# Compression weights read during the down layer, and the first two key/value units taken tile by tile, in a conditioned decoder trunk

## The chip, the cores and the metric

The kernel runs on all eight cores of one Trainium2 chip. Each core computes its own 64 prompt tokens and one of eight sample groups of 4 tokens, and repeats for itself what it needs of the whole prompt. No core waits for another inside the program. The metric is the device time of the slowest core in microseconds (us); lower is better.

## The reference

One decoder layer over 512 prompt tokens and 8 x 4 sample tokens, width 1024, in fp32:

```python
h = x + 0.5 * gate1 * swiglu(modulate(rms_norm(x)))
u = modulate(rms_norm(h))
q, kv_c, kv_s, kv_w, gates, conv_parts, merge = split(u @ w_in)
A = nsa_attend(q, compress_kv(kv_c, pe, w1, w2), selected(kv_s), window(kv_w))
h = h + gate2 * ((sig(gA) * (A @ w_nsa_out) + sig(gB) * conv) @ w_out)
h = h + 0.5 * gate3 * swiglu(modulate(rms_norm(h)))
y = rms_norm(h)
```

`compress_kv` is a small MLP over blocks of 32 rows: a first layer `w1` (2 x 1 MB, one part for keys, one for values), a position term `pe` through the same `w1`, a GELU, and a second layer `w2`. It is applied to cached rows (sample) and to the new rows (prompt).

## The kernel before, in words

Every fp32 product is made of three matmuls in a reduced fp32 format: a weight is split into a high part (on ACT, an `ACT.Copy`) and a low part (on DVE, a subtraction), and so are the activations. The order on each engine is written out by hand; semaphores join the engines.

**First feed-forward.** All 516 columns (512 prompt, 4 sample) are computed on every core: `gate_units` (gate and value, by a Strassen scheme, `strassen` at L1980) and then the down layer, 8 outputs of 4 weight units each (`unit`, matmuls at L1931, units 0 to 31). For unit u, SP reads the weights (`load`, L682, four buffers), ACT splits them when PE is two units behind (`split`, L894), DVE makes the low part (`lo`, L1286). After the fourth unit of an output m DVE adds the result to `h` (`residual(m)`, L1360 to L1364) and POOL squares and sums it (L774, L776).

**Modulation inside the down layer.** DVE also sums 24 tiles of the conditioning weights `w_ada` there (`add_tile`, L1267 and L1269, two instructions a tile). `SUM_AT` says after which unit each tile stands; SP reads tiles three ahead (L694, four places). PE sums them over partitions in three groups (`ada_sum`, L1891; `ada_turn`, L1901).

**Late weights.** All later weights are 121 pieces of 512 KB, numbered v, read by SP in order (`late_load`, L714) into landing places (`_places`), split by ACT (`late_split`, L914) and DVE (`late_lo`, L1304). v 0 to 3 are read during the down layer (units 10, 14, 18, 22), the rest behind the wait for its end. A place is read again once its last piece was used (`l_used`). SP's queue is in order, so a piece that waits holds all behind it.

**Norm between the stages.** At the end of the down layer SP reads `w1` (L737, L738) and `w2` (L739), then v 4 and on. PE runs `ada_sum(G_NORM)`, then `norm_sum(1)` (one-column matmuls, L1958 on POOL's sums and L1962 on ACT's square of the last tile, L919), `ada_turn`, and, when DVE (`inv_root`, L1309 to L1318) and ACT (a square root behind a table load, L921) have made the factors, `norm_spread` (L1971). Then DVE scales the 8 tiles of `h` (L1327 to L1332), ACT modulates and rounds them (L939, L933), DVE makes their low parts (L1353, `u_lo`). In `norm(1)` ACT and DVE also split v 0.

**Compression and keys/values.** PE goes on with `cached_layer` (64 instructions, L2107), which waits for `w1`, then `position_bias` (L2083), then six `kv_unit`s (48 records each, L2073) over v 0 to 5, with `position_total` (L2091) behind unit 2 and `prompt_layer` (L2128) behind unit 4. POOL gathers cached rows meanwhile (L807), and after `prompt_layer` reads the bias tables (L818 to L827) and adds a mask to them (L838, L841).

**Own tokens.** From v 6 on PE multiplies the core's own 70 or 68 columns with streamed weights (`own_unit`, L2217 to L2219), with attention jobs in between by a plan (`PLAN`).

Of the kernel before, what the change touches and what calls it, by code (L numbers as in the profile page):

```python
# [77 lines left out]
for x_ in range(N_SUM):  # L78
    SUM_AT.setdefault(2 + x_ * 30 // N_SUM, []).append(x_)
# [29 lines left out]
LS, FIRST = 8, 3  # L109
# [41 lines left out]
OPENS = {20: range(10, 13), 62: range(13, 17), 68: range(17, 19)}  # L151
LR = 19
# [3 lines left out]
def _places():  # L156
    free = [(p, None) for p in range(10)]
    for v in range(V_END):
        if v in OPENS:
            free = [(p, None) for p in OPENS[v]] + free  # L160
        place, earlier = free.pop(0)
        PLACE.append(place)
        EARLIER.append(earlier)
        free.append((place, v))
# [3 lines left out]
LOADS = [PLACE[:v].count(PLACE[v]) for v in range(V_END)]  # L168

# [101 lines left out]
def build(nc, d):  # L271

    with ExitStack() as ctx:
# [60 lines left out]
        raw_l_lo = at("raw_l_lo", 5 * SET, [P, 4, 1024], F32R)  # L334
        Fsb = at("Fsb", o_hx, [NH, LF])
# [8 lines left out]
        o_mix = [o_hx]  # L344
        uh2 = place(o_mix, "uh2", [P, KD, T], F32R)
        ul2 = place(o_mix, "ul2", [P, KD, T], F32R)
        u_end = o_mix[0]
        wh_l = place(o_mix, "wh_l", [P, 2, 1024], F32R)
        wl_l = place(o_mix, "wl_l", [P, 2, 1024], F32R)
# [6 lines left out]
        w1 = place(o_mix, "w1", [P, 2, 16, P])  # L356
# [29 lines left out]
        o_own = [o_hx]  # L386
# [98 lines left out]
        SUM_BANK = (0, 4)  # L485
        RINV_SLOT = (1, 1)
        NORM_TILE = [0, P, 2 * P, 3 * P, T - P]
        def ada_columns(g):
# [81 lines left out]
        def landing(v, lo=False):  # L570
# [6 lines left out]
            for first, n, places in ((0, 4, (raw_l, raw_l_lo)), (4, 2, (raw_e, raw_e_lo)), (11, 2, (raw_h, raw_h_lo)),  # L577
                                     (13, 4, (raw_b, raw_b_lo)), (17, 2, (raw_v, raw_v_lo))):
# [51 lines left out]
        s_ready, t_made, t_hi, t_lo = sem("s_ready"), sem("t_made"), sem("t_hi"), sem("t_lo")  # L630
        psum_free, silu_ready, hid_hi, hid_lo = sem("psum_free"), sem("silu_ready"), sem("hid_hi"), sem("hid_lo")
# [3 lines left out]
        land_in = [sem(f"land_in{i}") for i in range(8)] + ada_first_in + x_in + [cond_in]  # L635
# [30 lines left out]
        def _(e):  # L666
# [29 lines left out]
            def late_load(v):  # L696
# [3 lines left out]
                elif x == 4:  # L700
                    e.wait_ge(unit_used, U_END)
                elif 6 <= x < 10:
# [20 lines left out]
            for u in range(4 * KD):  # L723
# [9 lines left out]
                if u >= 8 and u % 4 == 2 and u < 24:  # L733
                    late_load((u - 8) // 4)

            e.wait_ge(unit_used, U_END)
            e.dma_start(w1[:, 0, :, :], d["w1"][:, 0]).then_inc(w1_first_in, 16)  # L737
            e.dma_start(w1[:, 1, :, :], d["w1"][:, 1]).then_inc(comp_in, 16)  # L738
            e.dma_start(w2[:, :, :], d["w2"]).then_inc(comp_in, 16)  # L739
            for v in range(4, V_END):  # L740
# [1767 lines left out]
```

## Time and profile before

| what | value |
|---|---|
| time of 3 runs, median (range) | 718.83 us (718.40 to 720.39) |
| the profiled execution: time, span of the slowest core | 718.8 us, 717.0 us |
| spans of the eight cores | 706.9 to 717.0 us |
| busy on the slowest core: PE, DVE, ACT, POOL | 94%, 76%, 50%, 13% |
| chain that ended last: PE, DVE, DMA, issue, ACT | 79%, 7%, 6%, 3%, 3% |
| HBM read, mean rate | 144.93 MB, 204 GB/s |

A busy share is an average over stages with different limits, so the stages are read one by one. Times in the views count from the start of the core's span. PEclk is the granted share of TensorE's clock (1.00 is 2.4 GHz, 0.50 is 1.2 GHz). "issue" is time in which an engine waited for nothing that the profile shows. An arrow names what ended the idle time before an instruction.

### The profile page before, as it was taken

The page shows a single profiled execution, that of the slowest core. Times are in us where ns is not written, and L with a number is a line of the kernel's source. Part 1 is how long each engine was busy: PE and PEld are TensorE (multiplying, and loading weights), DVE is VectorE, ACT ScalarE, POOL GpSimd, SP SyncE. Part 2 cuts the span into 40 slices and gives each one's busy share as a digit, 9 for nine tenths or more (in the row PEclk, how much of TensorE's full clock was granted, in tenths as well). Part 3 has the DMA queues.
Part 4 walks back from the last instruction along what each step waited for, and adds up shares of the span by engine and source line. Part 5 has one row for each costly group of instructions (what it writes and reads, how often), then busy time and mean ns, then how long its engine had stood idle before and what let it go on. Part 6 is the DMA issues. An engine that isn't in the chain of part 4 may idle for free.

```text
span 717.0 us, 12104 instructions; the slowest of 8 cores (706.9 to 717.0 us)
## 1 busy us (share of the span) xinstructions
PE 670.4 (94%) x4731; PEld 552.4 (77%) x4731; DVE 542.2 (76%) x868; ACT 359.0 (50%) x594; POOL 95.9 (13%) x104
## 2 busy tenths in 40 slices
PE   3859999999999999999999998899799999899996
PEld 0339988888899999999999997897446665566654
DVE  2446987777788999768688798256888669899985
ACT  2056555554455665621121218033567866787772
POOL 4243000000000000022112224616032000000000
PEclk9959999999999999999999998999799999899998
DMA  8963377877523333476767508248979999999990
GB/s 259 333 215 112 92 250 243 265 254 249 176 86 93 118 118 104 112 227 199 246 198 246 180 24 278 74 122 211 299 198 158 210 250 317 341 315 332 336 304 17
DMA packets 39072, 146.26 MB, mean 204 GB/s; under 512 B 5343, under 2 KB 5983, under 8 KB 35416
## 3 DMA queue, kind: packets, MB, share of 16 engines
q1 hardware_dynamic: 36592, 140.07, 63.3%
q0 software_dynamic: 1904, 4.89, 2.9%
q8 instruction: 38, 0.62, 0.4%
q10 hardware_dynamic: 520, 0.53, 0.3%
q14 instruction: 18, 0.15, 0.1%
HBM read 144.93 MB, written 1.07 MB: 204 GB/s over the span
## 4 chain that ended last, share of the span: by engine, by line
PE 79%; DVE 7%; DMA 6%; issue 3%; ACT 3%; SPq 0%; POOL 0%; DVEq 0%; ACTq 0%
PE PS L1980 28%; PE PS L1931 16%; PE PS L2217 7%; PE PS L2218 7%; PE PS L2219 6%; PE PS L2073 5%; DMA ada<-in_w_ada 4%; PE PS L1880 3%; PE PS L2107 1%; DMA raw<-in_w_dn 1%; DMA w<-in_w 1%; DVE raw_lo L1304 1%; DVE raw_l_lo L1304 1%; PE PS L2323 1%; PE PS L2307 1%
## 5 line engine op out<-in xcount | busy, mean ns | idle before, releaser
L1980 PE MATMUL PS<-X,wh 128*128 128x258 f32 x1120 | 204.6, 284 | 0.2 <-DVE wl L1370 0.2
L1980 PEld LDWEIGHTS PS<-X,wh 128*128 128x128 f32 x1120 | 173.2, 189 | 12.9 <-issue 7.9
L1980 PE MATMUL PS<-X,wl 128*128 128x258 f32 x560 | 158.2, 283 | 0.0
L1980 PEld LDWEIGHTS PS<-X,wl 128*128 128x128 f32 x560 | 105.7, 189 | 0.0
L894 ACT ACTIVATE wh<-raw 128x640 fp32r<-128x640 f32 (+2 forms) x34 | 27.7, 815 | 110.9 <-PE PS L1931 90.4
L1931 PE MATMUL PS<-hl,wh 128*128 128x258 f32 x352 | 71.1, 283 | 0.0
L959 ACT ACTIVATE wh<-S 128x512 fp32r<-128x512 f32 x80 | 50.3, 628 | 31.9 <-DVE S L1388 19.7
L1370 DVE TENSOR_TENSOR wl<-S,wh 128x512 fp32r<-128x512 f32 x80 | 55.0, 688 | 13.2 <-ACT wh L959 12.6
L774 POOL TENSOR_TENSOR sq<-h 128x516 f32<-128x516 f32 x11 | 15.0, 1364 | 342.2 <-DVE h L1364 332.4
L1931 PEld LDWEIGHTS PS<-hl,wh 128*128 128x128 f32 x352 | 54.6, 190 | 0.0
L1286 DVE TENSOR_TENSOR wl<-raw,wh 128x768 fp32r<-128x768 f32 (+2 forms) x35 | 32.8, 939 | 28.1 <-ACT wh L894 28.0
L1931 PE MATMUL PS<-X,wh 128*128 128x258 f32 x272 | 52.6, 284 | 0.3 <-DVE wl L1286 0.3
L959 ACT ACTIVATE wh<-raw 128x512 fp32r<-128x512 f32 x60 | 37.7, 628 | 28.2 <-PE PS L1980 28.2
L1931 PE MATMUL PS<-X,wl 128*128 128x258 f32 x240 | 48.4, 283 | 0.0
L1370 DVE TENSOR_TENSOR wl<-raw,wh 128x512 fp32r<-128x512 f32 x60 | 41.2, 688 | 6.5 <-ACT wh L959 6.1
L1269 DVE SCALAR_TENSOR_TENSOR acc_s<-ada_l,csil,acc_s 128x1024 f32<-128x1024 f32 x28 | 42.0, 1540 | 0.1
L1880 PE MATMUL PS<-ada,csil 128*32 128x512 f32 x192 | 29.4, 696 | 13.4 <-DMA page_rows<-in_page_rows 7.5
L1931 PEld LDWEIGHTS PS<-X,wh 128*128 128x128 f32 x272 | 41.1, 190 | 1.0 <-DVE wl L1286 0.6
L967 ACT ACTIVATE tmp<-PS 128x258 f32<-128x258 f32 x60 | 23.2, 387 | 30.2 <-PE PS L1980 29.9
L1931 PEld LDWEIGHTS PS<-X,wl 128*128 128x128 f32 x240 | 37.2, 189 | 0.0
L1388 DVE TENSOR_TENSOR S<-raw 128x512 f32<-128x512 f32 x40 | 27.4, 686 | 12.1 <-DMA raw<-in_w_gu 12.0
L1931 PE MATMUL PS<-h_ring,wh 128*128 128x258 f32 x112 | 22.7, 284 | 0.0
(554 smaller groups left out, 1476.2 us busy)
## 6 DMA issues: line engine op xcount, KB each, us to landing
ada<-in_w_ada SPq DMA_DIRECT2D x24, 1024.0 KB, 8.0
raw<-in_w_gu SPq DMA_DIRECT2D x44, 512.0 KB, 5.4
raw_l<-in_w_late SPq DMA_DIRECT2D x32, 512.0 KB, 10.9
raw<-in_w_late SPq DMA_DIRECT2D x31, 512.0 KB
ada_l<-in_w_ada SPq DMA_DIRECT2D x24, 512.0 KB, 5.1
raw_e<-in_w_late SPq DMA_DIRECT2D x16, 512.0 KB, 12.5
raw_h<-in_w_late SPq DMA_DIRECT2D x14, 512.0 KB, 10.6
raw_b<-in_w_late SPq DMA_DIRECT2D x14, 512.0 KB, 11.0
```

Source lines behind the costliest of these rows:

```text
L894: e.activation(wh[:, u % SPLITS, 0:n, :], raw[:, u % RAWS, 0:n, :], ACT.Copy).then_inc(hi_ready, 1)
L959: ins = e.activation(half_slot(wh, ug, q), operand(ug, i, j), ACT.Copy)
L1269: ins = e.scalar_tensor_tensor(out=o, in0=w, scalar=scalar, in1=o, op0=ALU.mult, op1=ALU.add)
L1286: e.tensor_tensor(wl[:, u % SPLITS, 0:n, :], raw[:, u % RAWS, 0:n, :], f(wh[:, u % SPLITS, 0:n, :]), ALU.subtract).then_inc(lo_ready, 1)
L1370: ins = e.tensor_tensor(half_slot(wl, ug, q), operand(ug, i, j), f(half_slot(wh, ug, q)), ALU.subtract)
L1880: ins = mm(PS[32 * q:32 * q + 32, ADA_BANK[g], 0:n], csil[:, k, :], w[:, n * q:n * q + n], start=(k == 0), stop=(k == KD - 1), skip_group_ ...
L1931: ins = mm(o[:, a, :], w[:, u % SPLITS, k, :], x(k0 + k, a), start=(first and k == 0 and w is wh and x is xh), stop=(last and k == n - 1 a ...
L1980: ins = mm(triple(i, PASS_BANK[j]), w[:, k, :], X[:, s, which, k, :], start=(j in (A11, A12, S1) and k == 0 and w is wh_ and which == 0), ...
L2073: ins = mm(o[:, a, :], w[:, k, :], x[:, k, HT * a:HT * a + HT], start=(k == 0 and w is wh_ and x is uh2), stop=(k == KD - 1 and w is wl_))
L2217: mm(o, xh[:, k0 + k, 0:rows], wh_[:, x, :], start=(k0 + k == 0), stop=False)
L2218: mm(o, xl[:, k0 + k, 0:rows], wh_[:, x, :], start=False, stop=False)
L2219: ins = mm(o, xh[:, k0 + k, 0:rows], wl_[:, x, :], start=False, stop=(k == nk - 1 and name not in ("out0a", "out1a")))
```

## The change

`w1` is split in two tiles. Its value part `w1b` is read after unit 18 of the down layer, its key part `w1a` after unit 22, into landing places 2 and 3; only v 0 and 1 are still read there. v 2 and 3 go behind the down layer's end, into two new places (`ONCE`, 19 and 20) that are used once; places 2 and 3 open for v 12 and 13, after `prompt_layer` (`prep_ready`). The 24 `w_ada` tiles stand after units 2 to 26 (before: 2 to 30), so their groups are taken by PE after units 11 and 20 (before: 12 and 22).

At the end of the down layer ACT and DVE split v 0 and 1 ahead of the norm, in the places of units 30 and 31. `norm_sum(1)` stands ahead of `ada_sum(G_NORM)`; ACT squares the last tile in two halves, the first when DVE has added the first half. DVE takes `keep_part(G_NORM)` behind `inv_root`, where `late_lo(0)` stood. PE then runs `norm_spread`, `ada_turn`, `cached_layer`, the new `two_kv_units` (key/value units 0 and 1 tile by tile, 96 records), `position_bias`, and units 2 to 5 as before. `uh2`, `ul2` and the tiles `wh_l`, `wl_l` change places in memory.

```diff
@@ -79 +79 @@
-    SUM_AT.setdefault(2 + x_ * 30 // N_SUM, []).append(x_)
+    SUM_AT.setdefault(2 + x_ * 26 // N_SUM, []).append(x_)
@@ -109 +109 @@
-LS, FIRST = 8, 3
+LS, FIRST, EARLY = 8, 3, 2
@@ -151,2 +151,2 @@
-OPENS = {20: range(10, 13), 62: range(13, 17), 68: range(17, 19)}
-LR = 19
+OPENS = {12: range(2, 3), 13: range(3, 4), 20: range(10, 13), 62: range(13, 17), 68: range(17, 19)}
+LR, ONCE = 21, (19, 20)
@@ -157 +157 @@
-    free = [(p, None) for p in range(10)]
+    free = [(p, None) for p in (0, 1, *ONCE, 4, 5, 6, 7, 8, 9)]
@@ -164 +164,2 @@
-        free.append((place, v))
+        if place not in ONCE:
+            free.append((place, v))
@@ -170,0 +172,3 @@
+FIRST_USES = [0] * 8 + [1] * 12 + [3]
@@ -334,0 +339 @@
+        w1a = at("w1a", 5 * SET + 2 * 4096, [P, 16, P])
@@ -344,0 +350,4 @@
+        wh_l = place(o_mix, "wh_l", [P, 2, 1024], F32R)
+        wl_l = place(o_mix, "wl_l", [P, 2, 1024], F32R)
+        u_at = o_mix[0]
@@ -348,2 +356,0 @@
-        wh_l = place(o_mix, "wh_l", [P, 2, 1024], F32R)
-        wl_l = place(o_mix, "wl_l", [P, 2, 1024], F32R)
@@ -356 +363,5 @@
-        w1 = place(o_mix, "w1", [P, 2, 16, P])
+        raw_o = at("raw_o", o_mix[0], [P, 2, 1024])
+        raw_o_lo = at("raw_o_lo", o_mix[0], [P, 2, 1024], F32R)
+        o_mix[0] += 2 * 4096
+        w1b = place(o_mix, "w1b", [P, 16, P])
@@ -386 +397 @@
-        o_own = [o_hx]
+        o_own = [u_at]
@@ -485,2 +496,2 @@
-        SUM_BANK = (0, 4)
-        RINV_SLOT = (1, 1)
+        SUM_BANK = (0, 0)
+        RINV_SLOT = (1, 3)
...
@@ -578 +592 @@
-                                     (13, 4, (raw_b, raw_b_lo)), (17, 2, (raw_v, raw_v_lo))):
+                                     (13, 4, (raw_b, raw_b_lo)), (17, 2, (raw_v, raw_v_lo)), (19, 2, (raw_o, raw_o_lo))):
@@ -630,0 +645 @@
+        last_half = sem("last_half")
@@ -635 +650,2 @@
-        land_in = [sem(f"land_in{i}") for i in range(8)] + ada_first_in + x_in + [cond_in]
+        land_in = ([sem(f"land_in{i}") for i in range(8)] + ada_first_in + x_in + [cond_in]
+                   + [vec_in, consts_in])
@@ -700 +716 @@
-                elif x == 4:
+                elif x in ONCE:
@@ -701,0 +718,2 @@
+                elif x in (2, 3):
+                    e.wait_ge(prep_ready, 1)
@@ -733,2 +751,6 @@
-                if u >= 8 and u % 4 == 2 and u < 24:
-                    late_load((u - 8) // 4)
+                if u in (10, 14):
+                    late_load((u - 10) // 4)
+                elif u == 18:
+                    e.dma_start(w1b[:, :, :], d["w1"][:, 1]).then_inc(comp_in, 16)
+                elif u == 22:
+                    e.dma_start(w1a[:, :, :], d["w1"][:, 0]).then_inc(w1_first_in, 16)
@@ -737,2 +758,0 @@
-            e.dma_start(w1[:, 0, :, :], d["w1"][:, 0]).then_inc(w1_first_in, 16)
-            e.dma_start(w1[:, 1, :, :], d["w1"][:, 1]).then_inc(comp_in, 16)
@@ -740 +760 @@
-            for v in range(4, V_END):
+            for v in range(2, V_END):
@@ -909 +929 @@
-                e.wait_ge(land_in[PLACE[v]], 16 * (LOADS[v] + 1 + (PLACE[v] >= 8)))
+                e.wait_ge(land_in[PLACE[v]], 16 * (LOADS[v] + 1 + FIRST_USES[PLACE[v]]))
@@ -913 +933 @@
-                    e.wait_ge(unit_used, U_END)
+                    e.wait_ge(unit_used, U_END - 3 if v < EARLY else U_END)
@@ -917,0 +938,2 @@
+                    e.wait_ge(last_half, 1)
+                    e.activation(rinv[:, 0:HT], h[:, KD - 1, 0:HT], ACT.Square).then_inc(sq_last, 1)
@@ -919 +941 @@
-                    e.activation(rinv[:, :], h[:, KD - 1, :], ACT.Square).then_inc(sq_last, 1)
+                    e.activation(rinv[:, HT:T], h[:, KD - 1, HT:T], ACT.Square).then_inc(sq_last, 1)
@@ -925,2 +946,0 @@
-                else:
-                    late_split(0)
@@ -1049,0 +1070,2 @@
+            for v in range(EARLY):
+                late_split(v)
@@ -1051 +1073 @@
-            for v in range(1, FIRST):
+            for v in range(EARLY, FIRST):
@@ -1336 +1358 @@
-                    late_lo(0)
+                    keep_part(G_NORM)
@@ -1360,2 +1382,4 @@
-                e.scalar_tensor_tensor(out=ht[:, 0:HT], in0=o[:, 0, :], scalar=gm[:, 0:1], in1=ht[:, 0:HT],
-                                       op0=ALU.mult, op1=ALU.add)
+                ins = e.scalar_tensor_tensor(out=ht[:, 0:HT], in0=o[:, 0, :], scalar=gm[:, 0:1], in1=ht[:, 0:HT],
+                                             op0=ALU.mult, op1=ALU.add)
+                if m == KD - 1:
+                    ins.then_inc(last_half, 1)
@@ -1558,0 +1583,2 @@
+                if u >= 4 * KD - EARLY:
+                    late_lo(u - (4 * KD - EARLY))
@@ -1562 +1587,0 @@
-            keep_part(G_NORM)
@@ -1565 +1590 @@
-            for v in range(1, FIRST):
+            for v in range(EARLY, FIRST):
@@ -1955,0 +1981,2 @@
+                if n:
+                    e.wait_ge(psum_free, O_DN1 + KD - 1)
@@ -1961,0 +1989,2 @@
+                    if n and t == 2:
+                        e.wait_ge(sq_last, 3)
@@ -2056 +2084,0 @@
-            ada_sum(G_NORM)
@@ -2058 +2086,2 @@
-            ada_turn(G_NORM)
+            ada_sum(G_NORM)
+            e.wait_ge(ada_copied, G_NORM)
@@ -2059,0 +2089,2 @@
+            ada_turn(G_NORM)
@@ -2060,0 +2092,15 @@
+            def two_kv_units():
+                for k in range(KD):
+                    e.wait_ge(u_lo, KD + k + 1)
+                    for j in range(2):
+                        if k == 0:
+                            e.wait_ge(l_lo, j + 1)
+                            e.wait_ge(psum_free, O_DN1 + KD - 1 + j)
+                        wh_, wl_ = (split_place(x, j).rearrange("p (k m) -> p k m", k=KD) for x in range(2))
+                        for w, x in ((wh_, uh2), (wh_, ul2), (wl_, uh2)):
+                            for a in range(2):
+                                ins = mm(out2(j)[:, a, :], w[:, k, :], x[:, k, HT * a:HT * a + HT],
+                                         start=(k == 0 and w is wh_ and x is uh2), stop=(k == KD - 1 and w is wl_))
+                        if k == KD - 1:
+                            ins.then_inc(l_used, 1)
@@ -2069,2 +2114,0 @@
-                    if j == 0:
-                        e.wait_ge(u_lo, KD + k + 1)
@@ -2079,0 +2124 @@
+                e.wait_ge(nt_ready, 2 * KD)
...
@@ -2098 +2142,0 @@
-                e.wait_ge(ms_ready, 2)
...
@@ -2129 +2173 @@
-                                 chp[:, lp, c, :, :].rearrange("p g n -> p (g n)"), w1[:, c, lp:16:8, :],
+                                 chp[:, lp, c, :, :].rearrange("p g n -> p (g n)"), w1_of(c)[:, lp:16:8, :],
@@ -2168,0 +2213 @@
+            two_kv_units()
@@ -2170 +2215 @@
-            for j in range(N_KV):
+            for j in range(2, N_KV):
```

## Rows read from the trace of the kernel before

**Rows 1.** Spans and granted clock of two of the eight cores.
```profile
core 0: 714.0 us, clock 0.971
...
core 3: 717.0 us, clock 0.969
```
**Rows 2.** The chain that ended last on core 3, around the norm: start us, us, what.
```profile
404.26 23.17 PE PS L1931 x192
...
427.45 7.32 DMA w<-in_w
...
434.90 9.72 PE PS L2107 x64
```
**Rows 3.** Stages: us, PE, PEld, DVE, ACT, POOL busy, PEclk, DMA share, GB/s.
```profile
492.00:510.00 18.00, 12.88 (x78) 8.48 (x78) 16.54 (x20) 10.16 (x12) 7.89 (x5) 0.85 0.85 253
...
616.00:660.00 44.00, 44.00 (x199) 26.49 (x199) 39.52 (x45) 34.82 (x46) 0.00 (x0) 0.99 1.00 330
```
**Rows 4.** Timeline of PE on core 3: start us, us, instruction, count, idle before.
```profile
427.55 1.07 PE L1891 MATMUL PS<-acc_s,cst 128*32 128x256 f32 x16
428.55 1.28 PE L1958 MATMUL PS<-ones,ssq 128*128 128x1 f32 x10
...
432.33 1.48 PE L1971 MATMUL PS<-rinv,ones 128*128 128x258 f32 x4 [1.11 <-DVE rinv L1314]
...
452.83 0.50 PE L2073 MATMUL PS<-uh,wh_l 128*128 128x258 f32 x2 [0.58 <-issue]
...
461.76 0.40 PE L2073 MATMUL PS<-uh,wl_l 128*128 128x258 f32 x2
...
467.77 0.50 PE L2091 MATMUL PS<-cst,part 128*128 128x1 f32 x4
...
479.86 3.67 PE L2128 MATMUL PS<-w,chp 128*64 128x256 f32 x32
```
**Rows 5.** Timeline of DVE on core 3, norm stretch.
```profile
431.05 0.17 DVE L1309 TENSOR_SCALAR root<-PS 128x5 f32<-128x5 f32 x1 [1.94 <-PE PS L1962]
...
432.52 1.22 DVE L1304 TENSOR_TENSOR raw_l_lo<-raw_l,wh_l 128x1024 fp32r<-128x1024 f32 x1
433.65 0.41 DVE L1327 TENSOR_TENSOR tmp<-h,PS 128x258 f32<-128x258 f32 x1
...
444.08 1.36 DVE L1353 TENSOR_TENSOR ul<-sg,uh 128x516 fp32r<-128x516 f32 x2 [0.53 <-ACT uh L933]
```
**Rows 6.** Timeline of ACT on core 3, norm stretch.
```profile
429.14 1.28 ACT L921 ACT_TABLE_LOAD   x1
```
**Rows 7.** Core 3, first part of the cached layer, columns as in rows 3.
```profile
434.90:439.60 4.70, 4.70 (x22) 4.70 (x23) 4.23 (x8) 4.67 (x8) 1.91 (x6) 0.50 0.99 267
```
**Rows 8.** Timeline of PE on core 0.
```profile
435.28 9.84 PE L2107 MATMUL PS<-ch,w 128*128 128x128 f32 x64 [1.11 <-DMA w<-in_w]
...
476.88 3.67 PE L2128 MATMUL PS<-w,chp 128*64 128x256 f32 x32
```
**Rows 9.** Timeline of PE on core 5.
```profile
430.61 8.52 PE L2107 MATMUL PS<-ch,w 128*128 128x128 f32 x64
```
**Rows 10.** Timeline of DVE on core 3, one output of the down layer.
```profile
330.91 2.48 DVE L1269 SCALAR_TENSOR_TENSOR acc_s<-ada_l,csil,acc_s 128x1024 f32<-128x1024 f32 x2
333.30 0.48 DVE L1360 SCALAR_TENSOR_TENSOR h<-PS,mods,h 128x258 f32<-128x258 f32 x1
...
334.27 0.83 DVE L1286 TENSOR_TENSOR wl<-raw,wh 128x640 fp32r<-128x640 f32 x1
335.02 4.31 DVE L1269 SCALAR_TENSOR_TENSOR acc_s<-ada_l,csil,acc_s 128x1024 f32<-128x1024 f32 x2
```
**Rows 11.** DMA issues of the page: times issued, KB each, median us to landing.
```profile
raw<-in_w_dn SPq DMA_DIRECT2D x16, 384.0 KB, 6.6
```
**Rows 12.** Timeline of POOL on core 3, behind the prompt's compression layer.
```profile
483.85 1.35 POOL L818 DMA_DIRECT2D bp<-scr_F  x2 [15.65 <-PE PS L2128]
...
495.19 5.50 POOL L841 TENSOR_TENSOR bp<-bp,bmask 128x2048 f32<-128x2048 f32 x1
```

More of the change, by code:

```diff
@@ L344, in build @@
         o_mix = [o_hx]
+        wh_l = place(o_mix, "wh_l", [P, 2, 1024], F32R)
+        wl_l = place(o_mix, "wl_l", [P, 2, 1024], F32R)
+        u_at = o_mix[0]
+        assert u_at - o_hx <= DOWN_K[1][0] * T * 4 * 2 and EARLY * 4096 <= DOWN_K[0][1] * T * 4
         uh2 = place(o_mix, "uh2", [P, KD, T], F32R)
@@ L355, in build @@
         bias_start = o_mix[0]
-        w1 = place(o_mix, "w1", [P, 2, 16, P])
+        raw_o = at("raw_o", o_mix[0], [P, 2, 1024])
+        raw_o_lo = at("raw_o_lo", o_mix[0], [P, 2, 1024], F32R)
+        o_mix[0] += 2 * 4096
+        assert o_mix[0] - 4096 * 2 >= o_tail - 4096 * 2 and o_mix[0] >= o_first
+        w1b = place(o_mix, "w1b", [P, 16, P])
         w1_end = o_mix[0]
@@ L484, in build, with w1_of @@
         ADA_BANK = (7, 6, 7, 6, 7, 5)
-        SUM_BANK = (0, 4)
-        RINV_SLOT = (1, 1)
+        SUM_BANK = (0, 0)
+        RINV_SLOT = (1, 3)
         NORM_TILE = [0, P, 2 * P, 3 * P, T - P]
+        def w1_of(c):
+            return (w1a, w1b)[c]
         def ada_columns(g):
@@ L2055, in _ @@
                         ada_turn(SUM_TAKEN[u - 3])
+            norm_sum(1)
             ada_sum(G_NORM)
-            norm_sum(1)
+            e.wait_ge(ada_copied, G_NORM)
+            norm_spread(1)
             ada_turn(G_NORM)
-            norm_spread(1)
+            def two_kv_units():
[12 more added lines that the diff above has]
+                            ins.then_inc(l_used, 1)
             def kv_unit(j):
@@ L2083, in position_bias @@
                         ins = mm(PS[32 * q:32 * q + 32, 6, P * c:P * c + P],
-                                 vec[:, V_PE + 16 * c + kt:V_PE + 16 * c + kt + 32], w1[:, c, kt, :],
+                                 vec[:, V_PE + 16 * c + kt:V_PE + 16 * c + kt + 32], w1_of(c)[:, kt, :],
                                  start=kt < 4, stop=kt >= 12, skip_group_check=True)
@@ L2106, in cached_layer @@
                         c0 = 2 * P * c + 1 - m
-                        ins = mm(PS[:, 4, c0:c0 + P].rearrange("p (g j n) -> p g j n", g=2, j=NPG), w1[:, c, x, :],
+                        ins = mm(PS[:, 4, c0:c0 + P].rearrange("p (g j n) -> p g j n", g=2, j=NPG), w1_of(c)[:, x, :],
                                  ch[:, :, lp, c, :, :].rearrange("p j g n -> p g j n"),
```

## The prediction

> **What bounds the kernel now.** I read four views in this order. The view of the cores says whose time counts: core 3 with 717.0 us, core 0 next with 714.0 [rows 1]. The profiled execution took 718.8 us, so 1.8 lie around its span; the median of the runs is 718.83, the same within 0.1, and no correction is made. The chain that ended last on core 3 says which stage the change can shorten: PE alone up to 427.45 us, then 7.32 us of reading `w1`, then PE again with the cached layer [rows 2]. So the first feed-forward's down layer is bound by PE, and the norm behind it is a hole in PE's work whose end is set by a transfer. The stages say what follows the hole: from 616 to 660 PE is busy for 44.00 of 44 us, with the DMA share at 1.00 and 330 GB/s [rows 3]. PE sets the pace there. From the start of the prompt layer to the end core 3 needs 717.0 - 479.86 = 237.1 us and core 0 714.0 - 476.88 = 237.1 [rows 1, 4, 8], although they start it 3 us apart. A shift ahead of the prompt layer therefore reaches the end in full, as long as the stretch behind it is fed. The last view is that of single engines around the norm; the terms come from it.
>
> **Term a, the start of the cached layer.** On core 3 `ada_sum` holds PE for 1.07 us at 427.55, and only then the one-column sums of the norm run; DVE begins `inv_root` at 431.05 [rows 4, 5]. With the two swapped these 1.07 us stand behind the sums, where PE has nothing else to do, and `inv_root` begins near 430.0. ACT's last square halved makes its half start earlier, when DVE has added the first half; its table load ended at 430.42 before [rows 6] and starts earlier with it, so it doesn't bind. PE's spread then starts 431.05 + 1.28 - 1.07 = 431.3 instead of 432.33, takes 1.48 and ends at 432.8 [rows 4, 5]. `ada_turn`, four small matmuls that now stand behind it, I take at 0.2. `w1` has long landed. The cached layer starts at 433.0 instead of 434.90 [rows 2]: **-1.9 us**. Of this some 1.1 is the wait for `w1` behind the spread's old end, 433.81, and the rest is the norm itself.
>
> **Term b, the cached layer's length.** It takes 9.72 us on core 3, and PE's granted clock is 0.50, the lower of its two levels, for its first 4.70 us [rows 2, 7]. PE had been idle for most of the time between the sums at 428.55 and the spread at 432.33 [rows 4]. Core 5 runs the same 64 instructions in 8.52 without the arrow to a DMA [rows 9]; that is the row nearest to the state after the change, in which PE's idle time is cut by `ada_sum` in its middle and the wait for `w1` is gone. I take 9.72 - 8.52: **-1.2 us**. The bounds are 0 (the same clock over the same work) and -2.35 (no half clock: half of 4.70).
> The Trainium skill, TensorE: Matmul & The Clock Gate, Part 1 ("What's actually happening"), has the lower clock as the state that an engine starts in and activity as what lifts it. By that rule shorter holes would leave the clock up and b would be -2.35. Rows 7 agree so far that the lower clock follows an idle stretch.
>
> **Term c, the surplus of core 3.** From the start of the prompt layer back to the end of the cached layer core 3 needs 479.86 - 444.62 = 35.24 us and core 0 476.88 - 445.12 = 31.76 [rows 2, 4, 8]. The 3.5 us between them are stalls of PE in the first key/value units that the profile puts down to "issue", as the 0.58 at 452.83 [rows 4]. No row names their cause. They stand while the burst of reads behind the down layer runs: `w1`, `w2` and eight late pieces. With 2 MB of `w1` gone from the burst and 1 MB (v 2, 3) added, it ends about 1 MB / 330 GB/s = 3 us sooner [rows 3], and PE's instructions stand in another order. Bounds 0 and -3.5. Neither end is nearer to a row, so I take the middle: **-1.75 us**.
>
> **What I cost at nothing, and its cover.**
> The two units tile by tile: on core 3 the last low part of the activations was ready at 444.08 + 1.36 = 445.44 [rows 5], and PE reached the units only behind the cached layer (444.62) and the position bias. So PE didn't wait for tiles, and the new order removes no wait there. After the change DVE begins the tiles about 1.8 earlier (`keep_part`, the 0.4 that I take from the 128x258 add of rows 5, for the 1.22 of `late_lo(0)`, and 1.0 from the swap), and the last is ready near 443.6. PE comes at 433.0 + 8.5 = 441.5 and takes 2 x (467.77 - 461.76) / 8 = 1.50 for a pair of tiles [rows 4], DVE (445.44 - 433.65) / 8 = 1.47 for one [rows 5]; PE starts behind several finished tiles and never catches up. If it did, it would cost tenths. The position bias moves behind the units: the same work, and it now covers DVE's copies out of the two banks.
> DVE in the down layer: per output of four units PE needs 132 / 192 x 23.17 = 15.93 us [rows 2]. DVE has four low parts at about 0.82 (3.3), two residual adds (0.97), and, with 24 tiles in 26 units instead of 30, up to four tiles: three at 2.48 and one that runs beside POOL's squares at 4.31 [rows 10]. That is 3.3 + 0.97 + 7.44 + 4.31 = 16.0, or 15.7 with tiles a little under the row's, against 15.93: it fits by nothing to spare, and a lead of about half a unit (2 us) is there to absorb it. The last five units carry no tile, so the low parts of v 0 and 1 (1.22 each [rows 5]) fit there. SP's order there: `w1b` and `w1a`, 1 MB each, replace 0.5 MB pieces and stand ahead of the next weights' reads, which land in 6.6 us [rows 11]; 3.2 us more for 1 MB at 330 GB/s make 9.8, against three unit periods of 4.0 that four buffers leave. Bounds 0 and +1.
> The waits that are new: `norm_sum` on the bank (its copies are older), `ada_turn` on DVE's `keep_part` (0.4 behind `inv_root`; the cached layer is queued behind it), the units on low parts and banks, the position bias on the transposed rows (POOL's gather, long past), ACT's late splits on a unit three back instead of the last (ACT has the idle time; the square queues behind them). SP's waits for v 12 and 13 are the one with weight: v 14 and all later pieces stand behind them in the same queue, until the prompt layer ends at 483.53. POOL starts its table reads then too, at 483.85 [rows 12], 1.5 MB. Three pieces, 1.57 MB, are asked for at the same moment; at 253 GB/s that is 6.2 us [rows 3]. DVE is busy for 16.54 of 18 us in the stretch behind, with a masked add of POOL of 5.50 beside it [rows 3, 12], and works on what is already in. I take 0, bound 6.2.
> **Sum:** -1.9 - 1.2 - 1.75 = -4.85; 718.8 - 4.85 = 713.95, in round numbers 714.0 us.
>
> **The rivals.**
> *Surplus gone wholly.* If the stalls of term c hang on the burst, core 3 falls below core 0, which then sets the end: 714.0 - 1.9 - 1.3 (its cached layer 9.84 to 8.52) + 1.8 = 712.6. For it: core 0 has no such stalls. Against: some core showed them in every run, since none took less than 718.4. Chance 0.14.
> *The clock never falls*: b is -2.35, 712.8. For it: `ada_sum` cuts the hole. Against: a hole of some 2 us is left, and all rows of this kernel have the clock low behind the norm. 0.08.
> *Late pieces and bias tables bunch* behind the prompt layer. Against: DVE's backlog in 492 to 510. For: what waits there is in order. Half of 6.2 given back makes 717.1, all of it 720.2. 0.15, of which 0.06 faster and 0.09 the same.
> The Trainium skill, DMA: Bandwidth & Descriptors ("Queues, rings and completion order"), has each DMA engine take turns between the queues that have work. By that rule the tables and the late pieces would share the rate and both land late. No row of before has the two side by side.
> *The stretch from 492 to 510 sets its own pace*: if DVE's 16.54 of 18 us [rows 3] were the bound with work that doesn't come earlier, the gain would be lost: 718.8. Against: cores 0 and 3 keep the same distance to the end. 0.07.
> *Slower: DVE falls behind in the down layer.* If a second tile per output runs beside POOL, an output costs DVE 4.31 - 2.48 = 1.8 more, 17.5 against 15.93. Over the six outputs that hold tiles throughout this is 6 x 1.6 = 9.6, less the lead of 2: 7.6, PE stalls for it, and 714.0 + 7.6 = 721.6. It decides as soon as two tiles in an output meet POOL. Against: POOL's work is one square and sum per output. 0.06.
>
> **How the numbers follow.** A measurement of this kernel can tell 0.3% from no change, about 2.2 us: 716.7 and 721.0 are the limits. Forecast 0.50; with the surplus gone, the clock up and the light part of the bunching 0.50 + 0.14 + 0.08 + 0.06 = 0.78 faster; 0.09 + 0.07 = 0.16 the same; 0.06 slower. Low end 711.3: core 0 with a full clock, 714.0 - 1.9 - 2.35 + 1.8 = 711.55, less 0.25 for a start a little earlier than a says. High end 717.7: the surplus stays and b is 0 (716.9), with 0.8 of bunching.
>
> **What would show each step.** In the changed profile the one-column sums stand ahead of `ada_sum`; the cached layer starts 5.5 us behind the down layer's end (7.4 before) with no arrow to a DMA, and takes 7.4 to 9.7; the two units show no wait for DVE; the prompt layer starts 45 to 47 us behind the down layer's end instead of 52; from there to the end it is still 237 us. The forecast is wrong if PE shows gaps in the down layer with arrows to DVE, if the stalls stay in the units, or if PE waits for late pieces behind the prompt layer.

## The result and the profile after

| what | before | changed |
|---|---|---|
| recorded times, median | 719.61 us (718.40, 718.83, 720.39, 739.24) | 733.13 us (729.50, 731.74, 734.53, 788.16) |
| recorded ratio, 95% interval | | 1.0163 [1.0118, 1.0208] |
| beside each other, second chip (`e5_same_again`) | 731.09 us, 31 executions | 732.91 us, 10; ratio 1.0016 [0.9984, 1.0047] |
| beside each other, fourth chip (`g1_same_third`) | 718.71 us, 36 | 723.79 us, 13; ratio 1.0034 [1.0005, 1.0064] |

Slower, where the prediction had 714.0 us and 711.3 to 717.7. Ratios leave out slow executions (one die over 1% longer than the other at a lower clock, or over 1.5% above the fastest of the same kernel), of the four recorded ones of the changed kernel the 734.53 and the 788.16. Three of the four times recorded for the kernel before are those shown ahead of the prediction; where both kernels ran beside each other, the change costs 0.2 to 0.3% by these ratios, not 1.6% (0.7% between the medians of all executions on the fourth chip). So two things have to be explained: why the gain is missing, and what the rest of the recorded time is.

The profiled execution (729.5 us) shows both. The cores first, to be held against [rows 1]:

```profile
core 0: 711.3 us, clock 0.973
...
core 2: 727.5 us, clock 0.933
core 3: 724.0 us, clock 0.929
...
core 7: 717.6 us, clock 0.969
```

Cores 2 and 3 had a lower clock than the six others, which ended at 708.6 to 717.6 (before: 706.9 to 717.0). In each of the four recorded executions of the changed kernel some cores had such a lower clock. Core 0 kept the full clock beside the short falls that it also had before, so it is read against its own rows [rows 8]. PE on core 0, from the end of the down layer to the prompt layer:

```profile
425.37 1.17 PE L1985 MATMUL PS<-ones,ssq 128*128 128x1 f32 x10
426.56 1.49 PE L1991 MATMUL PS<-ones,rinv 128*128 128x1 f32 x10
427.98 1.94 PE L1916 MATMUL PS<-acc_s,cst 128*32 128x256 f32 x16
429.85 1.71 PE L2000 MATMUL PS<-rinv,ones 128*128 128x258 f32 x4
431.39 0.38 PE L1926 MATMUL PS<-cst,part 128*128 128x128 f32 x2
431.61 3.74 PE L2151 MATMUL PS<-ch,w1a 128*128 128x128 f32 x32
435.18 3.74 PE L2151 MATMUL PS<-ch,w1b 128*128 128x128 f32 x32
438.67 0.49 PE L2103 MATMUL PS<-uh,wh_l 128*128 128x258 f32 x2
...
470.28 0.43 PE L2172 MATMUL PS<-w1a,chp 128*64 128x256 f32 x1
```

There is no arrow to a DMA and no hole: the conditioning sum (L1916) fills the norm's wait. The cached layer starts 6.1 us behind the down layer's end (425.5) instead of 7.4, and takes 7.3 us (431.61 to 438.9) instead of 9.84. The windows of core 0 say why (columns as in rows 3):

```profile
427.60:431.00 3.40, 3.40 (x22) 1.93 (x22) 1.68 (x6) 0.93 (x2) 0.00 (x0) 0.50 0.98 351
431.00:438.90 7.90, 7.90 (x71) 7.79 (x70) 7.23 (x12) 6.76 (x11) 3.30 (x7) 1.00 0.97 317
```

The lower clock still comes, but it lies under the conditioning sum and the spread, and is over when the cached layer starts. The prompt layer thus starts 44.8 us behind the down layer's end; before it was 49.0 on this core. (The down layer ends 2.4 us earlier on this core than before, 425.5 against 427.9, but that is scatter between cores: the mean of the eight is 426.2 before and 426.1 after. So the change costs nothing in the down layer, as the prediction had it.)

From there to the end it is 711.3 - 470.3 = 241.0 us, where both cores shown before needed 237.1 [rows 1, 4, 8]. Here the gain is lost. SP's queue (issues: start, from the first to the last of them) and POOL, core 0:

```profile
449.81 24.98 SPq L732 DMA_DIRECT2D raw_l<-in_w_late  x4
474.84 5.79 SPq L732 DMA_DIRECT2D raw_e<-in_w_late  x2
```
```profile
474.27 1.36 POOL L838 DMA_DIRECT2D bp<-scr_F  x2 [5.75 <-PE PS L2172]
...
493.54 0.81 POOL L855 DMA_DIRECT2D fulls<-in_convT  x1 [12.15 <-issue]
494.37 1.37 POOL L858 TENSOR_TENSOR bpc<-bp,bmask 128x124 f32<-128x124 f32 x1
495.82 5.54 POOL L861 TENSOR_TENSOR bp<-bp,bmask 128x2048 f32<-128x2048 f32 x1
```

SP asks for two pieces near 450, then waits 23 us for the prompt layer, and at 474 its pieces and POOL's tables start together. The windows ahead of that moment and behind it, and then the windows of the kernel before that lie nearest to them against its own prompt layer (476.88):

```profile
440.00:474.00 34.00, 34.00 (x338) 32.38 (x337) 17.81 (x28) 13.16 (x20) 18.60 (x17) 1.00 0.21 64
474.00:495.00 21.00, 17.74 (x136) 13.95 (x131) 10.54 (x19) 5.91 (x9) 6.11 (x11) 1.00 0.95 252
```
```profile
446.00:480.00 34.00, 33.90 (x314) 32.35 (x304) 16.78 (x25) 10.99 (x17) 16.05 (x15) 1.00 0.38 111
480.00:501.00 21.00, 19.19 (x150) 15.25 (x146) 14.07 (x19) 8.94 (x12) 12.60 (x14) 1.00 0.83 204
```

The DMA engines idle for most of 34 us (share 0.21, before 0.38) and are nearly full for the next 21 (0.95, before 0.83). The tables' landings (times issued, KB each, median us; before 6.7 and 7.7), and who waits (engine, for whom; total, times, longest), first ACT, then PE:

```profile
bp<-scr_F POOLq DMA_DIRECT2D x2, 512.0 KB, 10.2
...
bnew<-scr_F POOLq DMA_DIRECT2D x1, 0.5 KB, 15.8
```

```profile
ACT wl L934 <- DMA raw_e<-in_w_late: 6.0, 1, 6.0
```
```profile
PE PS L2335 <- ACT qtok L1124: 5.9, 1, 5.9
PE PS L2352 <- DVE qs L1797: 2.2, 1, 2.2
```

PE waits 5.9 us ahead of turning the queries (L2335), and 2.2 for the samples' queries behind it (L2352). The same two waits before, on this core:

```profile
PE PS L2307 <- DVE qs L1772: 2.8, 1, 2.8
PE PS L2290 <- ACT qtok L1102: 1.6, 1, 1.6
```

The piece that ACT waits for is v 15 (the second `raw_e`, asked for at 480.30, landed at 493.04). Its request is not late: in both kernels it comes 2.0 to 2.3 us ahead of the first own unit. But from request to landing it took 4.1 to 6.2 us on the eight cores before, and 9.4 to 12.7 us on the changed kernel's (core 4 has no record of the landing).

The second part is on cores 2 and 3. Core 2:

```profile
433.80:437.10 3.30, 3.30 (x31) 3.30 (x31) 3.27 (x6) 3.00 (x5) 1.76 (x4) 1.00 0.96 281
437.10:491.80 54.70, 54.52 (x468) 51.66 (x467) 27.15 (x45) 19.48 (x31) 24.40 (x29) 0.81 0.38 112
515.70:597.80 82.10, 80.76 (x370) 50.87 (x369) 55.45 (x143) 52.94 (x97) 9.95 (x17) 0.81 0.80 193
597.80:621.50 23.70, 21.70 (x112) 13.63 (x110) 22.13 (x33) 15.65 (x20) 0.00 (x0) 1.00 0.94 296
```

For some 160 us (437 to 598) the clock is granted at 0.81 of 2.4 GHz, neither of the two levels, on both cores of the pair at the same time; then it is full again. Inside this stretch, between 490 and 516, it falls twice to 0.50; the other cores have such falls there too. From the down layer's end core 2 needs 300.0 us, the six others 285.3 to 289.4.

### The profile page after: what moved, and what is told of

Its sections match the earlier page's. It is cut to its first block, busy times and chain, and to the rows that moved or that the text cites. A ratio compares the mean times of both kernels' runs of the same rounds, so it can differ in the third digit from the quotient of the medians.

```text
span 727.5 us, 12109 instructions; the slowest of 8 cores (708.6 to 727.5 us)
## 1 busy us (share of the span) xinstructions
PE 685.9 (94%) x4731; PEld 564.8 (78%) x4731; DVE 542.4 (75%) x868; ACT 359.5 (49%) x595; POOL 93.3 (13%) x104
## 3 DMA queue, kind: packets, MB, share of 16 engines
HBM read 144.93 MB, written 1.07 MB: 201 GB/s over the span
## 4 chain that ended last, share of the span: by engine, by line
PE 90%; DMA 5%; DVE 2%; issue 1%; ACT 1%; POOL 0%; SPq 0%; DVEq 0%; ACTq 0%
PE PS L2009 28%; PE PS L1956 19%; PE PS L2262 8%; PE PS L2263 7%; PE PS L2264 7%; DMA ada<-in_w_ada 4%; PE PS L2117 4%; PE PS L1905 3%; PE PS L1972 2%; PE PS L2103 2%; PE PS L2368 1%; PE PS L2352 1%; PE PS L2151 1%; DMA raw<-in_w_late 1%; DVE raw_lo L1326 1%
## 5 line engine op out<-in xcount | busy, mean ns | idle before, releaser
L2009 PEld LDWEIGHTS PS<-X,wh 128*128 128x128 f32 x1120 | 173.2, 189 | 12.7 <-issue 7.5
L1291 DVE SCALAR_TENSOR_TENSOR acc_s<-ada_l,csil,acc_s 128x1024 f32<-128x1024 f32 x28 | 40.4, 1483 | 0.0
L1905 PEld LDWEIGHTS PS<-ada,csil 128*32 128x32 f32 x192 | 4.2, 116 | 23.8 <-DMA ada<-in_w_ada 10.8
```

The lines of the kernel that those rows point to most:

```text
L1291: ins = e.scalar_tensor_tensor(out=o, in0=w, scalar=scalar, in1=o, op0=ALU.mult, op1=ALU.add)
L1905: ins = mm(PS[32 * q:32 * q + 32, ADA_BANK[g], 0:n], csil[:, k, :], w[:, n * q:n * q + n], start=(k == 0), stop=(k == KD - 1), skip_group_ ...
L2009: ins = mm(triple(i, PASS_BANK[j]), w[:, k, :], X[:, s, which, k, :], start=(j in (A11, A12, S1) and k == 0 and w is wh_ and which == 0), ...
```

## The experiments

A pair below means cores 0 and 1, 2 and 3, and so on; a "lowered pair" is one whose mean clock lies between 0.92 and 0.955, as that of cores 2 and 3 above. "Own units to scores" is the time from the first own unit to the first score of the samples (before: 24.3 to 25.3 us on all eight cores; changed, cores at full clock: 24.8 to 30.4).

**First chip of the experiments.** No execution of either kernel kept the full clock here (the kernel before 757.4 us), so only views and order count.

> The changed kernel once more, five rounds, for the two parts of the loss seen in its profile. Part one: on cores with a mean clock of 0.97 the stretch from the first own unit to the end took 229 us where the kernel before took 225. Part two: two cores ran at a granted clock of 0.812 from 437 to 598 us and ended 12 to 16 us behind the others. Theory A (the change calls up part two): most executions again have a pair or a die at a mean clock of 0.93 or below and take 727 us or more, while the kernel before on the same chip takes 718 to 721. Theory B (it is the chip's state and hits either kernel): as many executions of the kernel before are hit, and executions without it take 714 to 721.

760.1 us. Lowered clocks hit both kernels alike on this chip, as theory B has it. PE waits for the turned queries 3.0 to 6.4 us.

> The changed kernel with the prompt's compression layer behind key/value unit 3 instead of 4, so that the late pieces 12 and 13 and the bias tables are asked for about 6 us earlier. Theory 1 (the loss of 4 us behind the prompt layer comes from these pieces bunching with the tables): from the first own unit to the end 226 to 227.5 us instead of 229 on cores of clock 0.97, and the wait of PE for the turned queries falls from 4.4 to 5.9 us to under 4. Rival (the stretch from 490 to 510 us has its own pace, set by DVE and POOL's masked add): 229 stays.

```diff
+                elif j == 3:
+                    prompt_layer()
                 elif j == 4:
-                    prompt_layer()
                     cached_blocks()
```

755.2 us. The wait for the turned queries fell to 1.1 us or less on all cores, own units to scores from 24.2 to 30.5 down to 22.7 to 24.3. The rival of an own pace falls, and bunching holds, with one precision: v 12, v 13 and the tables are still asked for together, and the tables still take 7.4 to 12.9 us. But they are asked for 6 us earlier against the own units, and v 15, whose request stays where it was, lands 3.2 to 5.1 us after its request.

> The changed kernel with the prompt's compression layer behind key/value unit 2, and the bias tables behind unit 3, so that pieces 12 and 13 are asked for 12 us earlier and the tables behind them. Theory 1 (bunching): from the first own unit to the end 225 us as in the kernel before, the wait for the turned queries under 2 us, the slowest core of clock 0.97 4 us below that of the changed kernel, 708 to 714. Rival (own pace of the stretch): 229 stays and the time with it.

As above with `j == 2`, and POOL waits for four used pieces ahead of the tables. 756.4 us: wait 0.6 us or less, 21.5 to 24.8. The tables, now apart from the pieces, land in 4.9 to 8.0 us, as before the change (4.9 to 7.7). Earlier than unit 3 brings nothing more.

> The changed kernel with key/value units 0 and 1 one after the other, as before, instead of tile by tile. Theory (the order of the tiles is worth nothing, as the prediction has it): from the cached layer's end to the prompt layer the same 31.4 to 33.4 us, no wait of over 0.3 us for a tile's low part, the time as the changed kernel's within 1 us on cores of clock 0.97. Rival (the interleaving hides DVE's low parts): PE waits for low parts in unit 0, together 1 to 3 us. If the denser work calls up the lowered clock, it shows as often as in the changed kernel.

`two_kv_units()` replaced by `kv_unit(0)`, `kv_unit(1)`, with the waits for single tiles in unit 0. 760.7 us against 760.1. On core 2 the waits of PE over both units have no entry at all: no tile is waited for in either order, as the prediction had it.

**Second chip.**

> The changed kernel again, beside the kernel before, hoping for cores that keep the full clock. In the first profile of it the six cores with a mean clock of 0.97 ended at 708.6 to 717.6 us, the kernel before at 706.9 to 717.0. Theory (gain of 4 us ahead of the own units, loss of 4 behind): without stretches at 0.812 it takes 714 to 721 us, within 0.5% of the kernel before. Rival (the change itself calls up the 0.812): pairs of cores at a mean clock of 0.95 or less where the kernel before has none, and 727 us or more against 718 to 721.

732.9 us against 731.1 for the kernel before. The rival in its plain form falls: the kernel before is lowered here too, in 78 of 124 pairs. But the changed kernel has 34 of 40.

> The changed kernel with the prompt's compression layer behind key/value unit 3. In the earlier run of it the first attention scores of the samples came 22.9 to 24.3 us behind the first own unit, in the changed kernel 25.1 to 30.5, while no core kept the full clock. Theory (bunching of late pieces and tables): from the first own unit to the end 225 to 226.5 us against 229, and 709 to 716 us in all, faster than either kernel by 0.3 to 0.8%. Rival (something else behind the prompt layer takes the time back): 228 or more, no difference to the changed kernel.

729.0 us (40 of 40 pairs lowered, so its ratio, 1.0036 [0.9966, 1.0106], tells nothing of the edit); own units to scores 21.6 to 24.4. What PE waits for now, on core 1, and what DVE does there:

```profile
PE PS L2353 <- DVE qs L1797: 2.6, 1, 2.6
```
```profile
485.52 5.39 DVE L1326 TENSOR_TENSOR raw_l_lo<-raw_l,wl_l 128x1024 fp32r<-128x1024 f32 x1
```

A low part that takes 1.22 alone [rows 5] takes 5.39 here: POOL's masked add runs from 485.28 for 4.55 us.

> The changed kernel with both halves of the first compression layer's weights read behind the down layer, ahead of all other late reads, as before. Theory (the early read is worth the wait for it, about 1 us): the cached layer starts 7.3 us behind the down layer's end instead of 6.1, with PE waiting for a DMA, and the key/value units later by as much; 1 to 1.5 us more in all. Rival (the burst of reads also brings the issue stalls of the key/value units): these units take 2 us or more longer too. Second rival (the late start is given back behind): no difference.

734.5 us, 1.6 above the changed kernel; 1.0049 [1.0013, 1.0085] against the kernel before, where the changed kernel had 1.0016 [0.9984, 1.0047]. On core 1 PE waits 1.96 us for `w1a`; on four cores there is no such wait, and the mean core starts the cached layer 0.6 us later than in the profile of `e5_same_again`. The 1.6 us agree with the theory, but the intervals overlap, so the worth of the early read is not shown.

> The kernel before with one part of the change alone: the norm's one-column sums ahead of the conditioning sum, the conditioning sum in the wait, its copy on DVE behind the root. All reads, the key/value units and the rest as before. Theory (the order is worth 1 us of the norm, but the wait for the first layer's weights then sets the start): spread 1 us earlier, the cached layer at the weights' landing, 7.3 us behind the down layer's end as before, 0 to 0.5 us gained. Rival (shorter idle time raises the clock in the cached layer): that layer takes 8.5 us or less instead of 9.7, 1 us gained.

729.9 us against 731.1, 1.0011 [0.9958, 1.0064]. The cached layer starts 5.6 to 7.8 us behind the down layer's end and takes 7.6 to 9.3 us; no gain is clear of the noise. With this edit alone 35 of 40 pairs are lowered, about as many as in the changed kernel (34 of 40), against 78 of 124.

**Third chip.**

> The kernel before, profiled beside the others on one chip. Theory (the granted clock of 0.812 between 435 and 600 us belongs to the chip and the moment, not to the change): its profile too has cores at 0.812 from about 437 to 600, a mean clock near 0.935 there and spans of 718 to 732 us. Rival (the change calls it up): all cores at a mean clock of 0.97 and 707 to 717 us.

The profile has all cores at 0.966 to 0.978 and 706.4 to 717.3 us: on this chip the kernel before has no lowered pair (0 of 76 in the executions beside the next two). The two kernels that come next, on the same chip, do have lowered pairs. So the theory that the chip alone decides is not borne out.

> The changed kernel with the prompt's compression layer behind key/value unit 3, and POOL's masked adds as soon as the tables are in, ahead of its wait for the last key/value unit. Theory (behind the bunching stands DVE, held by the 4.6 to 5.5 us of the masked add while it makes low parts that the queries wait for): the add then lies beside units 4 and 5, where DVE idles 5 to 8 us, no low part of 5 us behind the first own unit, and from the first own unit to the first scores of the samples 20 to 21.5 us instead of 21.6 to 24.3: 1 to 3 us better than with the layer moved alone, 2 to 6 us below the changed kernel. Rival (the add holds DVE's copies out of the banks and so PE in the units): the own units start later by as much.

The layer moves as in `e2_prompt_after_3`, and POOL's two adds go ahead of its wait (of this second part only the first lines are shown):

```diff
+            e.wait_ge(table_in, 6 * 16)
+            e.tensor_tensor(bpc[:, :, :], bp[:, :, CMP0:512:16],
...
             e.wait_ge(l_used, N_KV)
             e.wait_ge(own_ready, 4)
             e.memset(qblk[:, :, :], 0.0)
```

Ratio to the kernel before 0.9956 [0.9925, 0.9988]. The four executions without a lowered pair took 714.6 to 716.9 us; the median of the kernel before is 718.3. Own units to scores 19.8 to 24.3 on cores at full clock. But 7 of 40 pairs were lowered, and the median over all ten is 725.5. POOL and PE's waits on core 0:

```profile
480.43 0.51 POOL L851 TENSOR_TENSOR bpc<-bp,bmask 128x124 f32<-128x124 f32 x1 [7.90 <-DMA bnew<-scr_F]
481.01 4.54 POOL L854 TENSOR_TENSOR bp<-bp,bmask 128x2048 f32<-128x2048 f32 x1
```
```profile
PE PS L2336 <- ACT qtok L1124: 1.9, 1, 1.9
PE PS L2353 <- DVE qs L1797: 0.9, 1, 0.9
```

The add moved 15 us ahead of the changed kernel's (495.82), not as far as wanted: it waits for the tables. Most of that comes from the layer's move: on core 0 of `e2_prompt_after_3` the add starts 0.4 us behind the first own unit, here 2.1 ahead of it. On core 1 it still runs at 489.12.

> As the one before, but with the prompt's compression layer behind key/value unit 2 and the tables behind unit 3. Theory: the late pieces and the tables are spread further, so the same as or up to 1 us better than with the layer behind unit 3. Rival (a late piece read earlier only waits): the same within 0.5 us.

1.0016 [0.9976, 1.0056]; six executions without a lowered pair took 715.3 to 718.4 us, in the median 716.3 (the four of the run before: 715.5). No better than the one before, and 6 of 56 pairs lowered.

**Fourth chip.** Here the kernel before has 0 lowered pairs of 144.

> The changed kernel, as the measure for the three beside it. Theory (its shorter rest of PE in the norm calls up the clock of 0.81): more pairs of cores at a mean clock of 0.93 to 0.95 than in the kernel before on the same chip. Rival (the chip alone): the same share of pairs, and 717 to 721 us in executions without such a pair, as the kernel before within 0.4%.

723.8 us; 6 of 52 pairs lowered. The seven executions with all pairs near 0.97 have a median of 721.4, the 35 of the kernel before 718.7. So the theory's count holds, and for the other executions the rival's 0.4%.

> The changed kernel with the conditioning sum ahead of the norm's one-column sums again; all else as changed. Theory (PE's rest): PE idles about 2.5 us in one piece ahead of the spread, the lower clock of 0.5 lies in the cached layer again and makes it 8.5 to 9.7 us instead of 7.3, it starts 1 us later, 7.0 us behind the down layer; pairs at 0.81 as rare as in the kernel before. At the full clock 2 to 3 us above the changed kernel. Rival (the rest has nothing to do with the 0.81): as many such pairs as in the changed kernel.

```diff
-            norm_sum(1)
             ada_sum(G_NORM)
+            norm_sum(1)
```

1.0073 [1.0048, 1.0098], 723.6 us; 1 of 48 pairs lowered. PE on core 2 of this run, and on core 2 of the run of the changed kernel beside it:

```profile
430.09 1.84 PE L2000 MATMUL PS<-rinv,ones 128*128 128x258 f32 x4 [1.48 <-DVE rinv L1336]
...
432.15 4.49 PE L2151 MATMUL PS<-ch,w1a 128*128 128x128 f32 x32
```
```profile
430.81 1.11 PE L2000 MATMUL PS<-rinv,ones 128*128 128x258 f32 x4 [0.60 <-DVE rinv L1336]
...
431.97 3.74 PE L2151 MATMUL PS<-ch,w1a 128*128 128x128 f32 x32
```

The order is worth 0.9 us of PE's wait and the cached layer's clock: 4.49 against 3.74 for its first half. At the full clock the old order costs 722.9 - 721.4 = 1.5 us, less than the 2 to 3 expected.

> The changed kernel with the prompt's compression layer behind unit 3, POOL's masked adds ahead of its wait, and the old order of the norm. Theory: at the full clock 714 to 718 us, 2 us above the same with the new order (714.6 to 716.9), but with fewer pairs at 0.81, so that its median is the lower one. Rival: as many pairs at 0.81, and slower by the norm's 2 us.

1.0001 [0.9973, 1.0029]; 1 of 48 pairs lowered. The nine executions at the full clock took 716.4 to 720.4 us, more than expected. The two edits give back what the change loses, and no more.

> The kernel before with the two edits alone: the prompt's compression layer behind unit 3, the masked adds ahead of POOL's wait. Theory (the masked add holds DVE ahead of the queries in the kernel before too): from the first own unit to the first scores of the samples 20 to 23 us instead of 24.3 to 25.4, and 714 to 717 us in all, 0.3 to 0.6% faster than the kernel before, with pairs at 0.81 as rare as there. Rival (before, the masked add is not what the queries wait for): the same time within 0.2%.

1.0010 [0.9979, 1.0042], no lowered pair of 48; for the time the rival holds. Own units to scores 19.1 to 26.2 us, and the mean core ends at 709.5 us (before: 711.9), but the slowest one gains nothing: in the profiled execution that is core 7, whose key/value units took 9 us longer in stalls that the profile calls "issue".

No version was faster than both kernels over all its executions. `e9_prompt3_mask_first` is faster at the full clock, by 0.4%.

## Why the prediction was wrong

The stage, the chain and the rule that a shift ahead of the prompt layer reaches the end "as long as the stretch behind it is fed" stood; the condition failed. On core 0, full clock in both kernels, the terms measured are: start of the cached layer -1.3 (predicted -1.9), its length -2.5 (-1.2), from it to the prompt layer 31.8 to 31.4, -0.4, and behind the prompt layer +3.9 (0). The sum is -0.3, not -4.85. In the mean of the cores (eight before, the six at full clock after) the four are -0.73, -1.72, +0.25 and +3.30, together +1.1.

**The step that failed first: "I take 0, bound 6.2"**, for v 12 and 13 behind the prompt layer. It cost 3.9 us here, and 1.4 to 5.3 on the six cores against the mean of 237.3 before. The cover that I named, DVE with work that was already in, wasn't there: ACT waited 6.0 us for a piece, and PE with it. The mechanism was my rival of bunching, to which I gave a chance of 0.15; it cost about half its bound in the mean. The bound itself left out a part: three pieces and the tables' 1.5 MB, 3.1 MB in all, were asked for at once, which is 12 us at the same 253 GB/s. What I had overlooked is the tables' side: they landed 10.2 to 15.8 us after their issue instead of 6.7 to 7.7, and the masked add that follows, which holds DVE, came later against PE (13.5 us behind the first own unit instead of 4.6).

v 15 shows it: asked for at the same point against the own units, it takes 9.4 to 12.7 us instead of 4.1 to 6.2, and 3.2 to 5.1 again when the requests ahead of it come 6 us earlier (`e2_prompt_after_3`); then PE's wait for the turned queries goes. The two edits together take the ratio from 1.0073 (`g2_old_norm_order`) to 1.0001 (`g3_fixed_old_order`) on the changed kernel, and do nothing for the slowest core of the kernel before (1.0010, `g4_edits_on_before`), though its mean core ends 2.4 us earlier. So a part of what they cure stood in the kernel before already; that the change brought the rest is what v 15 shows.

By the Trainium skill, DMA: Bandwidth & Descriptors ("Queues, rings and completion order"), queues with work take turns on an engine; the late landings of pieces and tables agree. That a DVE instruction with two inputs in SBUF contends with a POOL instruction that reads SBUF is in the Trainium skill, SBUF — State Buffer ("Who interferes with whom"); 5.39 us for 1.22 agrees.

**Term c had the wrong base.** I took half of core 3's surplus over core 0 as if the burst of reads made it. But the surplus did not go with the burst: before, the eight cores needed 31.3 to 35.2 us from the cached layer to the prompt layer, after it the six at full clock 31.3 to 33.4. The mean went from 32.3 to 32.6. It lay on cores 1 to 3 before (in `e7b_before_profile` on 1 and 3 again), and on cores 4 to 7 after. `g4_edits_on_before` had such stalls of 9 us on one core, and `e7_w1_late`, with `w1` back in the burst, has them on two cores, as `e5_same_again` without it. Their cause stays open. (The burst before held six late pieces, not the eight that I counted; the 1 MB of difference stands.) The slowest core of one execution is the extreme of eight, and its surplus is not there to be won.

**Terms a and b** had the right mechanisms and wrong sizes. a was 0.6 too large on core 0, and nearly nothing on the cores that had not waited for `w1` (core 5 started 6.3 behind the down layer before). I had taken the conditioning sum and the spread at their old lengths; under the lower clock they take 1.94 and 1.71 us instead of 1.07 and 1.48. On cores whose clock did not fall there (as cores 2 and 4 of `e5_same_again` and core 2 of `g1_same_third`) the cached layer starts 5.1 us behind the down layer. b was too small by half on core 0: the lower clock now lies under the conditioning sum and the spread, so the layer came out as in my rival of a clock that never falls, though the clock did fall. `g2_old_norm_order` puts the lower clock back into the cached layer. In the mean of the cores a and b are worth 2.4 us together, less than the 3.1 that I took, since the mean core had less to gain than core 3.

**The clock of 0.81 was in none of my cases.** In the recorded profile it makes the slowest core, and most of the recorded 1.6% comes from it: without a lowered pair the change costs 721.4 / 718.7, 0.4%. It depends on the chip, but also on the kernel. On the two chips where the kernel before has none (0 of 220 pairs), kernels with the new norm order have 19 of 148, with the old order and the rest of the change 2 of 96, and the two edits alone 0 of 48. The 2, and 2 of the 19, lie in executions in which the other pair of their die was lower still; on these two chips a lowered pair beside one at the full clock comes with the new order alone. So it goes with the norm's order; that it is PE's shorter rest, and not something else that the order moves, is argued and not shown. The one chip that has the changed kernel with both orders shows such pairs in 3 of 13 executions against 0 of 12 (0 of 24 with `g3_fixed_old_order`), which is not many.

## What to carry to other kernels

Moving a read earlier frees its old place in the queue, but each place that it takes opens later, and what waits for it holds everything behind it in an in-order queue: write down what will be asked for in one moment when that gate opens, on all queues together, before costing it at nothing. Take the base of a term from the mean of the cores or of several executions, not from the slowest core of one. And where a change fills an engine's last rest, look at the granted clock core by core before believing either a gain or a loss.

## What the runs showed of the hardware

A third level of PE's clock, 0.81, in pairs of cores at the same time, for some 160 us with falls to 0.50 inside, mostly from 3 to 12 us after the clock had come back from 0.50 behind the norm (`e5_same_again`, `g1_same_third`, the recorded profile). Core 4 of `e5_same_again` had it from 434.9 us on without such a fall. On the first chip of the experiments it came from 58 us on, for 4 to 163 us at a time. The Trainium skill, TensorE: Matmul & The Clock Gate, Part 1 ("Seeing it yourself"), tells of a peak-current limit of 13/16 of the clock once three cores of a die run dense matmuls, for the whole die. The level agrees (0.812). The rest differs here: in the recorded profile cores 0 and 1 had 1.00 from 437 to 490 us while 2 and 3 of the same die had 0.81, and all four ran PE almost without a pause (124.9 of 125 us or more) from 300 to 425 us at 1.00.
